# Log sums of stick-breaking attention as rounded high and low products of 384 columns, with the scores of two head pairs issued one weight unit earlier

### Which function is being tuned?

```python
def stick_breaking_attention(qkv):
    ...
    for blk in range(S // SB_BLOCK):
        t0 = blk * SB_BLOCK
        t1 = t0 + SB_BLOCK
        zb = jnp.einsum('bhtd,bhsd->bhts', q[:, :, t0:t1], k[:, :, :t1]).astype(jnp.float32) * scale
        ...
        mask = s_idx[None, :] < t_idx[:, None]
        log_keep = jnp.where(mask, jax.nn.log_sigmoid(-zb), 0.0)
        log_between = lax.cumsum(log_keep, axis=3, reverse=True) - log_keep
        att = jnp.where(mask, jnp.exp(jax.nn.log_sigmoid(zb) + log_between), 0.0)
        outs.append(jnp.einsum('bhts,bhsd->bthd', att.astype(v.dtype), v[:, :, :t1]))
```

### Which lines change?

- The masked softplus `sbp` is rounded to fp32r on ScalarE (`sp_hi`), and VectorE subtracts to get the rest (`sp_lo`). The two triangular constants are also rounded to fp32r once, at the start.
- `log_between` forms, for each head, a product of 384 columns with `neg_ge_r` and one of 128 columns with `neg_one_r`, for the high and for the low part. Before it formed three fp32 products of 256, 128 and 128 columns.
- `scores(0)` and `scores(1)` are issued before the last k or v unit: in layer 0 between the two halves of v, in layer 1 before the second k unit. Layer 1 takes its units in the order v, v, q0, k0, q1, k1.
- ScalarE and VectorE start the softplus of pair 0 correspondingly earlier.

```diff
--- before.py
+++ after.py
@@ -70,7 +70,7 @@
        + [("xv", 0), ("xq", 0), ("xq", 1), ("xv", 1)] + [("xo", j) for j in range(2)])
-MIX_OF = (MIX, MIX[4:6] + MIX[0:4] + MIX[6:])
+MIX_OF = (MIX, MIX[4:6] + [MIX[i] for i in (0, 2, 1, 3)] + MIX[6:])
 NMIX = len(MIX)
@@ -201,9 +201,11 @@
         a_lo = sb("a_lo", [P, NT, HEADS], F32R)
-        neg_ge = sb("neg_ge", [P, P])
+        neg_ge = sb("neg_ge", [P, P], over="xc")
         tri_lt = sb("tri_lt", [P, P])
-        neg_one = sb("neg_one", [P, P])
+        neg_one = sb("neg_one", [P, P], over="xc", skip=512)
+        neg_ge_r = sb("neg_ge_r", [P, P], F32R)
+        neg_one_r = sb("neg_one_r", [P, P], F32R)
         one = sb("one", [P, P])
@@ -252,6 +254,7 @@
         y_hi, y_lo = flat(u_hi)[:, 0:D], flat(u_lo)[:, 0:D]
+        sp_hi, sp_lo = (xn_r[:, 768 * i:768 * i + 768].rearrange("p (a b) -> p a b", a=2) for i in range(2))
         sg = sbl[:, :, 0:256]
...
@@ -332,6 +336,10 @@
+        def head_pair(p):
+            return ps[:, 2 + 2 * (p % 2):4 + 2 * (p % 2), 0:384]
@@ -559,6 +567,8 @@
             act.activation(tri_gt_r[:, :], tri_gt[:, :], ACT.Copy).then_inc(tri_r, 1)
+            act.activation(neg_ge_r[:, :], neg_ge[:, :], ACT.Copy).then_inc(neg_r, 1)
+            act.activation(neg_one_r[:, :], neg_one[:, :], ACT.Copy).then_inc(neg_r, 1)
             for l in range(DEPTH):
@@ -596,14 +606,40 @@
-                for n, j in [("q", 0), ("q", 1), ("k", 0), ("k", 1)]:
-                    o = result(l, n, j)
+                def softplus_tail(p):
+                    act.wait_ge(sb_z, 4 * l + p + 1)
+                    if 4 * l + p >= 1:
+                        act.wait_ge(sb_sp, 4 * l + p)
+                    link(act.activation(sbl, head_pair(p), ACT.Abs))
+                    link(act.activation(sbl, sbl, ACT.Exp, scale=-1.0))
+                    act.activation(sbl, sbl, ACT.Ln, bias=1.0).then_inc(sb_ln, 1)
+                def softplus_hi(p):
+                    act.wait_ge(sb_sp, 4 * l + p + 1)
+                    if 4 * l + p >= 1:
+                        act.wait_ge(sb_lp, 4 * l + p)
+                    act.activation(sp_hi, sbp, ACT.Copy).then_inc(sp_hi_made, 1)
+                def exp_att(p):
+                    act.wait_ge(sb_lp, 4 * l + p + 1)
+                    if 4 * l + p >= 1:
+                        act.wait_ge(sb_y, 4 * l + p)
+                    act.activation(sba, head_pair(p), ACT.Exp).then_inc(sb_exp, 1)
+                for i, (n, j) in enumerate([m for m in MIX_OF[l] if m[0] in ("q", "k")]):
+                    if (l, i) == (1, 3):
+                        feed(UNIT_OF[l, n, j] + 1)
+                        softplus_tail(0)
+                    o = result(l, n, j) if (l, i) != (1, 3) else None
+                    if o is None:
+                        act.wait_ge(unit_used, UNIT_OF[l, n, j] + 1)
+                        o = ps[:, OUT_NO[l, n, j, 0] % 2, :]
                     c = (0 if n == "q" else 4) + 2 * j
...
                                    scale=(HD ** -0.5 if n == "q" else 1.0)).then_inc(out_read_act, 1)
-                    if (n, j) == ("q", 1):
-                        feed(UNIT_OF[l, "k", 0] + 2)
+                    if i == 1:
+                        feed(UNIT_OF[l, n, j] + 3)
                         act.wait_ge(dt_sum, l + 1)
@@ -613,30 +649,21 @@
                 if l == 0:
+                    feed(UNIT_OF[l, "v", 1] + 1)
+                    softplus_tail(0)
                     for t in range(NT):
...
                         act.activation(va[:, t, :], o, ACT.Copy).then_inc(out_read_act, 1)
+                        if t == 0:
+                            softplus_hi(0)
+                else:
+                    softplus_hi(0)
+                    feed(UNIT_OF[l, "k", 1] + 2)
...
-                def softplus_tail(p):
-                    z = ps[:, 2 + 2 * (p % 2):4 + 2 * (p % 2), 0:384]
-                    act.wait_ge(sb_z, 4 * l + p + 1)
-                    if 4 * l + p >= 1:
-                        act.wait_ge(sb_sp, 4 * l + p)
-                    link(act.activation(sbl[:, :, :], z, ACT.Abs))
-                    link(act.activation(sbl[:, :, :], sbl[:, :, :], ACT.Exp, scale=-1.0))
-                    act.activation(sbl[:, :, :], sbl[:, :, :], ACT.Ln, bias=1.0).then_inc(sb_ln, 1)
-                def exp_att(p):
-                    act.wait_ge(sb_lp, 4 * l + p + 1)
-                    if 4 * l + p >= 1:
-                        act.wait_ge(sb_y, 4 * l + p)
-                    act.activation(sba[:, :, :], ps[:, 2 + 2 * (p % 2):4 + 2 * (p % 2), 0:384],
-                                   ACT.Exp).then_inc(sb_exp, 1)
@@ -658,17 +685,19 @@
-                softplus_tail(0)
                 softplus_tail(1)
                 exp_att(0)
+                softplus_hi(1)
                 pad(0)
...
                 y_out(0)
+                softplus_hi(2)
                 pad(2)
...
                 exp_att(2)
+                softplus_hi(3)
                 pad(3)
...
@@ -1100,17 +1129,22 @@
                 def blocks(t):
-                    return t[:, :, :].rearrange("p h (b c) -> p h b c", b=3)[:, :, 0:3:2, :]
+                    return t.rearrange("p h (b c) -> p h b c", b=3)[:, :, 0:3:2, :]
                 def softplus(p):
-                    z = ps[:, 2 + 2 * (p % 2):4 + 2 * (p % 2), 0:384]
                     dve.wait_ge(sb_ln, 4 * l + p + 1)
                     if 4 * l + p >= 1:
-                        dve.wait_ge(sb_lp, 4 * l + p)
-                    link(dve.scalar_tensor_tensor(sbp[:, :, :], z, 0.0, sbl[:, :, :], ALU.max, ALU.add))
+                        dve.wait_ge(sp_lo_made, 4 * l + p)
+                    link(dve.scalar_tensor_tensor(sbp, head_pair(p), 0.0, sbl, ALU.max, ALU.add))
                     dve.tensor_tensor(out=blocks(sbp), in0=blocks(sbp),
...
+                def softplus_lo(p):
+                    dve.wait_ge(sp_hi_made, 4 * l + p + 1)
+                    if 4 * l + p >= 1:
+                        dve.wait_ge(sb_lp, 4 * l + p)
+                    dve.tensor_tensor(out=sp_lo, in0=sbp, in1=sp_hi.bitcast(F32), op=ALU.subtract).then_inc(sp_lo_made, 1)
@@ -1150,18 +1184,23 @@
+                feed(UNIT_OF[l, "k" if l else "v", 1] + 1)
+                softplus(0)
+                softplus_lo(0)
                 feed(UNIT_OF[l, "k" if l else "v", 1] + 2)
-                softplus(0)
                 softplus(1)
                 mask_att(0)
+                softplus_lo(1)
                 conv(0)
...
                 softplus(2)
+                softplus_lo(2)
                 y_lo_out(0)
...
                 mask_att(2)
+                softplus_lo(3)
                 y_lo_out(1)
@@ -1615,23 +1654,27 @@
+            def wide_half(l, name, p, half, a_hi, a_lo, ready=None):
...
             def by_token_wide(l, name, p, a_hi, a_lo, ready=None):
...
+                wide_half(l, name, p, 0, a_hi, a_lo, ready)
+                wide_half(l, name, p, 1, a_hi, a_lo, ready)
@@ -1736,25 +1779,14 @@
                 ins.then_inc(dtT_ps, 1)
-                by_feature(l, "q", 1, u_hi, u_lo)
+                by_feature(l, *(("k", 0) if l else ("q", 1)), u_hi, u_lo)
                 pe.wait_ge(dtT_out, l + 1)
...
                 ins.then_inc(dt_ps, 1)
-                for j in range(2):
-                    by_feature(l, "k", j, u_hi, u_lo)
-                pe.wait_ge(dt_a, l + 1)
-                pe.matmul(ps[:, 7, 64:80], tri_le[:, :], sdt[:, 3, 1, :], start=True, stop=True)
-                pe.matmul(ps[:, 7, 80:96], tri_gt[:, :], sdt[:, 3, 0, :], start=True, stop=True).then_inc(dt_cum, 1)
-                if l == 0:
-                    by_token_wide(l, "v", 0, u_hi, u_lo)
...
                 def scores(p):
-                    pe.wait_ge(out_read_act, out_reader(OUT_NO[l, "k", 1, 0])[1])
+                    pe.wait_ge(out_read_act, out_reader(OUT_NO[l, "k", p // 2 if l else 1, 0])[1])
                     if p >= 2:
@@ -1770,15 +1802,15 @@
-                    pe.wait_ge(sb_sp, 4 * l + p + 1)
+                    pe.wait_ge(neg_r, 2)
+                    pe.wait_ge(sp_lo_made, 4 * l + p + 1)
                     for a in range(2):
                         o = ps[:, 2 + 2 * (p % 2) + a, :]
-                        pe.matmul(o[:, 0:S], neg_ge[:, :], sbp[:, a, 0:S], start=False, stop=False,
-                                  skip_group_check=True)
-                        pe.matmul(o[:, P:S], neg_one[:, :], sbp[:, a, S:S + P], start=False, stop=False,
-                                  skip_group_check=True)
-                        ins = pe.matmul(o[:, S:S + P], neg_ge[:, :], sbp[:, a, S:S + P], start=False, stop=True,
-                                        skip_group_check=True)
+                        for part in (sp_hi, sp_lo):
+                            pe.matmul(o[:, 0:S + P], neg_ge_r[:, :], part[:, a, :], start=False, stop=False,
+                                      skip_group_check=True)
```

(42 more changed lines are left out.)

### What does the profiler show before the change?

How to read it: one execution, slowest core, us unless ns; L and a number is a source line. 1 busy time by engine, 2 the same in 40 slices (tenths; PEclk the granted TensorE clock), 3 DMA queues, 4 the chain that set the end, 5 groups by cost and what they waited for, 6 DMA issues and landing times.

```text
span 1576.5 us, 24077 instructions
## 1 busy us (share of the span) xinstructions
PE 1552.0 (98%) x9052; PEld 1357.9 (86%) x9052; DVE 1200.1 (76%) x1079; ACT 976.0 (62%) x972; POOL 82.5 (5%) x82
## 2 busy tenths in 40 slices
PE   7999999999999999999999999999999999999998
PEld 7999999899998999999788888888888888888886
DVE  5586675555445487675789998989989899898996
ACT  4563545544445564645577777777777777677774
POOL 3012100000000112100000000000000000000000
PEclk9999999999999999999999999999999999999999
DMA  7334553554554334555479998899989999899993
GB/s 273 134 117 172 191 189 145 178 189 185 186 187 160 108 134 160 187 189 213 160 270 373 365 358 340 343 371 357 365 328 349 375 358 367 327 349 373 348 374 128
DMA packets 57236, 404.98 MB, mean 257 GB/s; under 512 B 6848, under 2 KB 6976, under 8 KB 8656
## 3 DMA queue, kind: packets, MB, share of 16 engines
q1 hardware_dynamic: 56016, 399.77, 67.5%
q0 software_dynamic: 1152, 4.26, 0.9%
HBM read 402.96 MB, written 1.05 MB: 256 GB/s over the span
## 4 chain that ended last, share of the span: by engine, by line
PE 94%; DVE 3%; ACT 2%; issue 1%; DMA 0%; DVEq 0%; SPq 0%; POOL 0%; ACTq 0%
PE ps L1589 29%; PE ps L1591 28%; PE ps L1590 28%; PE ps L2143 1%; PE ps L1656 1%; PE ps L1860 1%; ACT whi L889 1%; DVE wlo L981 1%; PE ps L1776 0%; ACT whi L501 0%; DVE wlo L1490 0%; PE ps L1672 0%; DMA h<-x 0%; PE ps L1922 0%; PE ps L2104 0%
## 5 line engine op out<-in xcount | busy, mean ns | idle before, releaser
L1490 DVE TENSOR_TENSOR wlo<-raw_e,whi 128x2048 fp32r<-128x2048 f32 x261 | 597.6, 2292 | 73.3 <-ACT whi L889 65.6
L889 ACT ACTIVATE whi<-raw_e 128x2048 fp32r<-128x2048 f32 x261 | 499.3, 1914 | 56.2 <-PE ps L1591 43.4
L981 DVE TENSOR_TENSOR wlo<-raw,whi 128x2048 fp32r<-128x2048 f32 x113 | 266.7, 2364 | 134.8 <-ACT whi L501 134.5
L501 ACT ACTIVATE whi<-raw 128x2048 fp32r<-128x2048 f32 x113 | 216.3, 1915 | 103.8 <-PE ps L1591 103.0
L1589 PE MATMUL ps<-whi,xn_r 128*128 128x512 f32 x696 | 278.6, 400 | 0.6 <-issue 0.6
L1591 PE MATMUL ps<-wlo,xn_r 128*128 128x512 f32 x696 | 272.3, 391 | 0.0
L1590 PE MATMUL ps<-whi,o_both 128*128 128x512 f32 x696 | 271.3, 390 | 0.0
L1589 PE MATMUL ps<-u_hi,whi 128*128 128x256 f32 x912 | 260.4, 286 | 0.5 <-DVE wlo L981 0.5
L1590 PE MATMUL ps<-u_hi,wlo 128*128 128x256 f32 x912 | 258.0, 283 | 0.0
L1591 PE MATMUL ps<-u_lo,whi 128*128 128x256 f32 x912 | 257.9, 283 | 0.0
L1589 PEld LDWEIGHTS ps<-u_hi,whi 128*128 128x128 f32 x912 | 174.8, 192 | 5.9 <-issue 3.1
(11 more groups left out here) (334 smaller groups left out, 2022.9 us busy)
## 6 DMA issues: line engine op xcount, KB each, us to landing
raw_e<-units SPq DMA_DIRECT2D x264, 1024.0 KB, 4.9
raw<-units SPq DMA_DIRECT2D x115, 1024.0 KB, 4.9
xtok<-mem POOLq DMA_DIRECT2D x2, 1024.0 KB, 5.5
xc<-gain_rows POOLq DMA_DIRECT2D x4, 512.0 KB, 6.4
h<-x SPq DMA_DIRECT2D x2, 512.0 KB, 4.6
out<-xn SPq DMA_DIRECT2D x1, 512.0 KB, 2.7
out<-xn SPq DMA_DIRECT2D x2, 256.0 KB, 2.6
wdt<-w_dt SPq DMA_DIRECT2D x1, 64.0 KB, 5.1
```

Source lines behind the costliest of these rows:

```text
L501: act.activation(whi[:, u % HL, :], raw_at(u), ACT.Copy).then_inc(hi_made, 1)
L889: act.activation(whi[:, (MOE0 + j) % HL, :], raw_e[:, (RAW + j) % RAW_E, :], ACT.Copy).then_inc(hi_made, 1)
L981: dve.tensor_tensor(out=wlo[:, u % HL, :], in0=raw_at(u), in1=whi[:, u % HL, :].bitcast(F32), op=ALU.subtract).then_inc(lo_made, 1)
L1490: dve.tensor_tensor(out=wlo[:, (MOE0 + j) % HL, :], in0=raw_e[:, (RAW + j) % RAW_E, :], in1=whi[:, (MOE0 + j) % HL, :].bitcast(F32), op=AL ...
```

### How fast was the old version?

| what | value |
|---|---|
| time, median of 3 runs | 1577.47 us (1577.28 to 8829.29) |
| the profiled execution | 1578.19 us, span 1576.5 us |
| granted TensorE clock | 0.999 |
| PE busy | 1552.0 us (98%) |
| DVE busy | 1200.1 us (76%) |
| ACT busy | 976.0 us (62%) |
| chain that ended last | PE 94%, DVE 3%, ACT 2%, issue 1% |

### What was expected?

TensorE was taken to bound both attention stages: 1577.5 us before, less 5.0 for log sums, plus 0.3 for copies and 1.8 for VectorE's subtraction, gave 1574.6 us, between 1571.0 and 1579.0.

### Faster or slower?

Slower: a run takes 0.9% more time than it did.

The changed kernel took 1591.14 us (1588.73 to 1595.25 over 4 runs) against 1577.38 us for the kernel before: ratio 1.009, 95% interval 1.0077 to 1.0102. The forecast was 1574.6 us, at most 1579.0. One of the four runs of the kernel before was a slow execution of 8829.29 us, and the ratio is of the fast ones. The profiled execution of the changed kernel is the longest of its four: it took 1595.25 us with a span of 1593.4 us, 16.9 us more than before, and its mean granted TensorE clock was 0.992 where it had been 0.999.

The account below looks back on a forecast made before the run.

Parts of the forecast that it names:

- the sum: Whole kernel: 1577.5 - 5.0 + 0.3 + 1.8 = 1574.6 us, with terms only for the start and the attention stages.
- The shorter log sums: TensorE in both attention stages: a head pair costs 1.12 instead of 1.74 us, saving 5.0 us over eight pairs.
- The copies at the start: Two small copies at the kernel's start, allowed 0.3 us on the path.
- VectorE's share: Attention: the subtraction adds 3.8 us of VectorE work a layer, of which about 0.9 us a layer is given back.
- The stated way to the slower side: Attention: VectorE has no slack, its whole 3.8 us a layer reaches TensorE as waits, 1580.4 us; no separate chance given.
- what is added lies beside TensorE: Start and attention: copies, ScalarE rounding and VectorE subtraction run off TensorE; 0.3 us plus about 0.9 us a layer allowed.
- The chain that ended last: Layer 1's attention: this chain stays on TensorE until the last head pair is attended, so the 5.0 us saving lies on it.

### Why was the prediction wrong?

The main cause of the 13.8 us is not one thing but two, and neither was in the sum: where the new rounding stands in ScalarE's list (8.3 us, 1584.15 - 1575.87) and where ScalarE's expert loop came to stand in its list of instructions (7.6 us, 1583.45 - 1575.87). With the roundings of the last two pairs put behind the next split and the loop moved on by 111 empty instructions, the changed kernel took 1575.87 us against 1577.74 us for the kernel before in the same session (ratio 0.9989, 0.9979 to 0.9998). So the change itself, freed of both, is worth -1.9 us, and 8.3 + 7.6 - 1.9 = 14.0 us.

**The shorter log sums: right in the sum.** The prediction said that a pair of heads would cost TensorE 1.12 us instead of 1.74 us, 5.0 us less over eight pairs. The trace shows 0.29 us for each step of 384 and 128 columns, 1.15 us a pair. The two estimates in it were each off and made up for each other, which was luck: 384 columns took 0.23 us where 0.17 us was put, and 128 columns took 0.06 us where 0.11 us was put.

**The copies at the start: not seen.** They were to cost 0.3 us, but the first weight product began at 20.6 us where it had begun at 21.0 us.

**VectorE's share: right in size.** The subtraction was to give back 0.9 us a layer. With both losses mended TensorE waited 3.0 us for low halves, 0.8 us before, so 1.1 us a layer. The 0.9 us was an expectation and not worked out, so that it fits is in part luck. The stated way to the slower side, that all of VectorE's 3.8 us a layer would reach TensorE, was not what happened: with the same VectorE work and the roundings elsewhere in ScalarE's list, the kernel was 7.7 us faster than the changed one.

**The step that failed first: "what is added lies beside TensorE".** The prediction put the rounding on ScalarE at nothing and did not ask where it stands. It stands ahead of the next unit's split and waits for VectorE's softplus, which stands behind VectorE's convolution, which needs the split before. That makes a ring through both helpers of 10.0 us a unit (splits at 67.99, 77.99 and 87.99 us), where TensorE takes 8.8 us or less. The chain that ended last, which was to stay on TensorE until the last pair, lay on ScalarE and VectorE from 67.42 to 93.35 us. ScalarE had 0.84 us of work in the rounding and 4.14 and 3.71 us of waits in front of it. TensorE ran dry for 2.8 us in each layer, its clock was then granted at 1.2 GHz for a while (0.83 as the mean of 10 us), and in layer 0 the 1.5 us that it had gained by the third pair turned into 2.6 us lost by the fourth. Moving only the roundings of the last two pairs behind the split took the changed kernel from 1591.14 to 1583.45 us. The diff shows the parts of this: a step that waits for the other engine, placed in front of the step on which that engine depends.

**The step that failed second: the sum stopped at the attention stages.** Seventeen more instructions on ScalarE moved the start of its expert loop from instruction 851 to 868. At each of the two jumps back to its start ScalarE then stood still for 5.8 and 6.1 us, all but the first half microsecond or so with its input ready, while instructions were fetched (three packets of 8 KB at each; 31 packets in all on that queue instead of 20). TensorE waited 5.9 us over both jumps, and its clock fell behind them. The kernel before with nothing but 17 empty instructions more on ScalarE took 1583.9 us, 6.2 us more than before, and the changed kernel with 111 more took 1584.15 us, 7.0 us less than without them. What the runs show is that the loop's place was the same, counted modulo 128, in the kernels that ran without a stall (starts at 851 and 979), and another in those that stalled (868). Where exactly the border lies stays open.

Runtime: NRT & Kernel Launch, a page of the Trainium skill, says in its section Instruction fetch mechanics that a taken branch to a target outside the engine's current two pages has to fetch the target before it goes on. The trace agrees in kind, with the 5.83 us of idle time between the last instruction of one pass and the first of the next. The same section gives blocks of 16 KiB, 256 instructions each. Counted from the start of the list they do not tell the loops apart: the loop from 851 to 1160 and the one from 868 to 1177 lie in the same two of them, and only the second one stalled, while the loop from 979 to 1288 lies in three and did not. But the trace does not show how many instructions stand ahead of the list. An estimate from the page's 256 and the three starts: with 103 to 119 instructions ahead, the loop would fit into two blocks at 851 and 979 and need three at 868. No run tests this.

What is not accounted for: the log sums gave 8 x (1.74 - 1.15) = 4.7 us, and less the remaining waits that would be 4.7 - 2.2 = 2.5 us, where 1.9 us was measured. The order of the scores was not tried by itself.

### What carries over to other kernels?

When a step that waits for another engine is added to an in-order list, ask what stands behind it, and whether the other engine needs that to get to the step waited for. If so, the two lists form a ring, and its period, not the duration of the new step, is to be compared with the period of the bounding engine. And when instructions are added ahead of a long hardware loop, compare the number of instruction packets on the page before and after: a change of place alone cost 0.4% here (17 empty instructions, 1577.74 to 1583.9 us), and looked like a fault of the change.

### What did the runs show of the hardware?

- A loop of 310 instructions on ScalarE jumped back without a visible cost (0.57 us in front of its first instruction, spent on TensorE's product) when it started at instruction 851 or 979, and stood for 5.2 to 6.9 us when it started at 868.
- A wait of TensorE can cost more than itself. In the changed kernel 2.8 us of waiting in layer 0 stood ahead of a stretch with a mean granted clock of 0.83, and from the third pair's products by v to the fourth's TensorE took 4.1 us longer than before. The same wait of 2.8 us in layer 1 had 0.83 behind it in the changed kernel (3.8 us longer) and 0.66 in the one with 111 more instructions (5.1 us longer), and behind the loop's stalls the clock sometimes stayed at 1.00.
- The kernels with such waits spread over 2.2 to 6.5 us from run to run, the one with both edits over 0.8 us and the kernel before over 1.4 us. In the changed kernel the mean granted clocks of the four runs go with their times: 0.992, 0.994, 0.996 and 0.997 for 1595.25, 1591.52, 1590.76 and 1588.73 us. In the other kernels the clocks lie too close together to show it.
- An fp32r product of 384 columns followed by one of 128 took 0.29 us together; the fp32 products that they replaced took 0.87 us for a head, the fp32r ones 0.57 us for its high and low part.
